# Warming TensorE ahead of the own blocks, and reordering ScalarE and VectorE in the pair stage and the tail of a hybrid RWKV and sparse attention block

### What does this kernel compute?

```python
h = rms_norm(x, norm_mix_pre)
z = h @ w_in                          # split in r, zw, k, v, za, zg | q, k, v, qi, ki, wi
# RWKV group: z mixed with the row before, z + (z_prev - z) * mu
decay = exp(-exp(-softplus(-(w0 + tanh(zw) @ w2)) - 0.5))
a, g = sigmoid(a0 + za @ a2), sigmoid(zg) @ g2
kk = k * k_k;  kk = kk / max(sqrt(sum(kk * kk)), 1e-12)     # per head
k = k * (1 + (a - 1) * k_a)
# recurrence over time with (r, decay, k, v, kk, a), group norm, bonus, times g
# attention group: scores of an index, its 256 best keys per query, softmax over them
x = x + rms_norm(concat(rwkv, attention) @ w_out, norm_mix_post)
x = x + rms_norm(relu(rms_norm(x, norm_ffn_pre) @ w_ffn1) ** 2 @ w_ffn2, norm_ffn_post)
x = x + rms_norm((p @ w_ple) * sigmoid(rms_norm(x, norm_ple_pre) @ w_ple_gate), norm_ple_post)
```

### What was edited?

- Opening: TensorE runs eight matmuls of 384 columns, whose result is not used, once the first square on VectorE is there. Then it sums the eight squares of the second half in one go, and only then multiplies the first own block. The sums of the first half stand together behind the ninth own block. The scaling of the own columns is shared by ScalarE and VectorE. The shifted eviction of the second bank moves behind the scaling of the other half.
- Pair stage: ScalarE squares the next pair's keys before it rounds the next block and copies the values, and the copy of the values moves behind the root. GpSimd's sum for v and ScalarE's second scaling for it become one operation of VectorE. VectorE multiplies by `k_k` in the same operation as by the norm. Two search steps stand between the root and the scan in place of three, and 14 remaining steps stand ahead of the block inversion in place of 12, so that 4 follow it in place of 2.
- Tail: one more unit is rounded and split ahead of the second norm's squares and root; the p input is rounded two units later. The last sigmoid and product are cut in two, and VectorE takes the last squares.

```diff
-BITS_BEFORE_BLOCKS = 12
+BITS_BEFORE_BLOCKS = 14
...
-                    for q in (V_T, A_F, KB0, KB1):
+                    for q in (A_F, KB0, KB1, V_T):
...
-            def first_gates(p):
+            def root_kk(p):
                 act.wait_ge(norms_kk, p + 1)
                 act.activation(norms, ps_a[:, 0:QUARTER], ACT.Sqrt).then_inc(rooted_kk, 1)
+
+            def first_gates(p):
                 act.wait_ge(low_rate, p + 1)
                 act.activation(rate, ps_w[:, :], ACT.Sigmoid, bias=pars[:, p, W0:W0 + 1]).then_inc(gates, 1)
                 act.wait_ge(low_a, p + 1)
...
                 act.activation(fac[:, V_T, :], zv[:, 0:SEQ], ACT.Copy, scale=pars[:, p, MU_V:MU_V + 1]).then_inc(v_scaled, 1)
-                act.wait_ge(v_scaled, 2 * p + 1)
-                act.activation(zv[:, 1:], zv[:, 1:], ACT.Copy, scale=less[:, p, MU_V:MU_V + 1]).then_inc(v_scaled, 1)
...
-            act.wait_ge(gain_loaded, 16)
-            for b in range(KB):
-                if b % 2 == 0:
-                    square(1, b)
+            for b in range(0, KB, 2):
+                square(1, b)
+                if b == 0:
+                    act.wait_ge(gain_loaded, 16)
                 gain_own(b)
             take_root(0, 1)
             for b in range(KB):
...
             for n in range(HEADS):
                 relu(n)
             copy_and_round(PAIR0 + 1)
+            square_kk(0)
             for p in range(PAIRS):
-                square_kk(p)
                 if p:
                     copy_lower(p - 1)
+                root_kk(p)
+                if p:
+                    copy(PAIR0 + 2 * p + 1)
                 first_gates(p)
                 mix_rate(p)
                 exponentials(p)
...
                 scale_v(p)
                 copy_gate(p)

-                act.wait_ge(multiplied, PAIR0 + 2 * p + 4)
-                round_w(PAIR0 + 2 * p + 5)
-                copy(PAIR0 + 2 * p + 3)
+                if p + 1 < PAIRS:
+                    square_kk(p + 1)
+                    round_w(PAIR0 + 2 * p + 5)
             copy_lower(PAIRS - 1)
+            copy_and_round(AK0 + 1)
             for f in range(AK0 + 2, AV0):
                 copy_and_round(f)
             for f in range(AV0 + RING, FULLS):
...
...
-            def mix_v(p):
-                v = fac[:, V_T, :]
-                pool.wait_ge(v_scaled, 2 * p + 2)
-                pool.tensor_tensor(v, zv[:, 1:], v, ALU.add).then_inc(v_mixed, 1)
...
             for p in range(PAIRS):
                 remainder_w(PAIR0 + 2 * p + 4)
                 remainder_w(PAIR0 + 2 * p + 5)
-                mix_v(p)
...
             pe.wait_ge(consts_set, 1)
+
+            pe.wait_ge(other_squared[1], 1)
+            for _ in range(8):
+                pe.matmul(ps_a[:, 0:BVEC], kept.ones[:, :], squares[1][1][:, 0:BVEC], start=True, stop=True)
+            for b in range(KB):
+                sum_squares(1, b)
             wait_own(0)
             for b in range(KB):
-                pe.wait_ge(h_own_ready, b + 1)
+                pe.wait_ge((h_own_ready, other_h_own_ready)[b % 2], b // 2 + 1)
                 last = own_part(0, b)
-                if b == KB - 1:
-                    last.then_inc(own_multiplied, 1)
-                sum_squares(1, b)
+            last.then_inc(own_multiplied, 1)
             multiply_own(1)
             multiply_own(2, [(1, functools.partial(spread_norm, 0, 1))])
             multiply_own(3, [(4, spread_bias)])
-            for j in range(4, 7):
+            for j in range(4, 9):
                 multiply_own(j)
-            for n in range(NH):
-                multiply_own(7 + n, [(KB // 2 - 1 + b, functools.partial(sum_squares, 0, KB // 2 * n + b)) for b in range(KB // 2)])
+            for b in range(KB):
+                sum_squares(0, b)
             multiply_own(9)
             multiply_own(10, [(0, functools.partial(spread_norm, 1, 0))])
...
+            def gain_own(b):
+                dve.tensor_scalar(h_own[:, b, :], x_at[:, 1, b, HALF - SHIFTED:], gain[:, b:b + 1], None, ALU.mult).then_inc(other_h_own_ready, 1)
+
...
-                dve.tensor_scalar(kk, k, pars[:, p, K_K:K_K + 1], None, ALU.mult).then_inc(kk_ready, 1)
-                dve.wait_ge(kk_ready, p + 1)
+
+            def mix_v(p):
+                v = fac[:, V_T, :]
+                dve.wait_ge(v_scaled, p + 1)
+                dve.scalar_tensor_tensor(v, zv[:, 1:], less[:, p, MU_V:MU_V + 1], v, ALU.mult, ALU.add).then_inc(v_mixed, 1)
...
             for b in range(1, KB, 2):
                 square(1, b)
+                if b == 1:
+                    dve.wait_ge(gain_loaded, 16)
+                gain_own(b)
             invert(0, 1)
-            dve.wait_ge(gain_loaded, 16)
-            dve.wait_ge(h_own_ready, KB)
+            dve.wait_ge(h_own_ready, KB // 2)
+            dve.wait_ge(other_h_own_ready, KB // 2)
...
             invert(1, 0)
-            evict_shifted(1, slice(3, QI0))
             dve.wait_ge(spread, 2)
             for b in range(KB):
                 scale(1, 0, b)
+            evict_shifted(1, slice(3, QI0))
             for b in range(KB):
                 remainder_h(1, 0, b)
...
-            first_left = 5 * PAIRS - 2
+            first_left = 4 * PAIRS - 2
             for p in range(PAIRS):
                 dve.wait_ge(rooted_kk, p + 1)
                 link(dve.tensor_scalar(norms, norms, 1e-12, None, ALU.max))
                 dve.reciprocal(norms, norms).then_inc(kk_inverted, 1)
-                for n in range(3):
+                for n in range(2):
                     find_bit(dve, link, kept, compared, next(bits))
                 dve.wait_ge(gates, 2 * p + 1)
                 dve.tensor_tensor_scan(csum, keep, rate, 0.0, ALU.mult, ALU.add).then_inc(rates, 1)
                 dve.wait_ge(kk_spread, p + 1)
-                dve.tensor_tensor(kk, kk, ps_w[:, :], ALU.mult).then_inc(kk_normed, 1)
+                dve.scalar_tensor_tensor(kk, k, pars[:, p, K_K:K_K + 1], ps_w[:, :], ALU.mult, ALU.mult).then_inc(kk_normed, 1)
...
                 dve.wait_ge(factors, p + 1)
                 if p + 1 < PAIRS:
                     mix_k(p + 1)
+                mix_v(p)
+                if p + 1 < PAIRS:
                     find_bit(dve, link, kept, compared, next(bits))
                     find_bit(dve, link, kept, compared, next(bits))
...
                 take_root(2 * i)
                 round_unit(at["ple", 0, 0] + WR - 2 if i else 1)
                 round_h(i)
+                round_unit(at["ple", 0, 0] + WR - 1 if i else 2)
                 for n in range(NH):
                     square(2 * i + 1, n, x[:, cut[n]])
                 take_root(2 * i + 1)
-                if i:
-                    round_unit(at["ple", 0, 0] + WR - 1)

             norm_pair(0, [(tail.mixed, NH + n + 1) for n in range(NH)])
-            round_unit(2)
-            act.wait_ge(p_loaded, 16)
-            act.activation(p_hi[:, :, :], p_raw[:, :, :], ACT.Copy).then_inc(p_rounded, 1)
             for u, (what, j, g) in enumerate(TAIL_UNITS):

-                if what != "ple" and u != LAST_DOWN:
+                if u == 2:
+                    act.wait_ge(p_loaded, 16)
+                    act.activation(p_hi[:, :, :], p_raw[:, :, :], ACT.Copy).then_inc(p_rounded, 1)
+                if what != "ple" and u not in (1, LAST_DOWN):
                     round_unit(u + WR - 1)
                 if what == "down" and g == 0 and j == FF_GROUPS - 2:
                     act.wait_ge(f_turned, FF_GROUPS)
...
                     act.wait_ge(multiplied, u + 1)
                     act.wait_ge(inverted, 2)
                     act.activation(sq[:, j % 2, :], up[:, j % 2, :], ACT.Relu, scale=inv[:, 1:2]).then_inc(relued, 1)
+                if u == 1:
+                    round_unit(u + WR - 1)
                 if what == "ple":
                     norm_pair(1, [(multiplied, FFN_ENDS[n] + 1) for n in range(NH)])
-                if what == "gate" and g == 1:
+                if (what, j, g) == ("gate", 0, 1):
                     act.wait_ge(multiplied, u + 1)
                     act.wait_ge(inverted, 4)
                     act.activation(gate[:, cut[j]], acc[j], ACT.Sigmoid, scale=inv[:, 3:4]).then_inc(gated, 1)
-                    if j == NH - 1:
-                        act.activation(root[:, 3:4], kept.eps[:, :], ACT.Sqrt)
-                    act.wait_ge(y_ready, j + 1)
+                    act.wait_ge(y_ready, 1)
                     square(4, j, gate[:, cut[j]])
-            take_root(4)
+                if (what, j, g) == ("gate", 1, 1):
+                    act.wait_ge(multiplied, u + 1)
+                    for c in pieces:
+                        act.activation(gate[:, cut[j]][:, c], acc[j][:, c], ACT.Sigmoid, scale=inv[:, 3:4]).then_inc(gated, 1)
+                    act.activation(root[:, 3:4], kept.eps[:, :], ACT.Sqrt)
+            act.wait_ge(means, 4 + 1)
+            act.wait_ge(last_squared, 1)
```

(39 more changed lines are left out.)

### What did one profiled run look like?

How to read it: one execution, slowest core, us unless ns; L and a number is a source line. 1 busy time by engine, 2 the same in 40 slices (tenths; PEclk the granted TensorE clock), 3 DMA queues, 4 the chain that set the end, 5 groups by cost and what they waited for, 6 DMA issues and landing times. The chain is left out here.

```text
span 615.9 us, 13848 instructions; the slowest of 8 cores (607.5 to 615.9 us)
## 1 busy us (share of the span) xinstructions
PE 558.4 (91%) x5888; PEld 428.6 (70%) x5888; DVE 425.4 (69%) x765; ACT 288.5 (47%) x403; POOL 77.9 (13%) x74
## 2 busy tenths in 40 slices
PE   0999999997979799999989999999989879999994
PEld 0689885674747568888757778778765458888872
DVE  1098257796868789939546667667735588999975
ACT  2144164675646455110324434443334477787764
POOL 0003311222130404121010011111010000000000
PEclk9999999997979899999999999999999999999998
DMA  8976711015153250770340232433065699999900
GB/s 229 306 235 146 201 36 35 34 35 153 38 156 65 88 128 35 194 259 7 62 137 4 71 126 88 138 139 106 3 221 180 223 325 345 348 346 347 341 32 35
DMA packets 54381, 92.35 MB, mean 150 GB/s; under 512 B 17008, under 2 KB 37552, under 8 KB 49968
## 3 DMA queue, kind: packets, MB, share of 16 engines
q1 hardware_dynamic: 54032, 90.42, 47.0%
q10 hardware_dynamic: 288, 1.05, 0.6%
HBM read 79.39 MB, written 12.06 MB: 148 GB/s over the span
## 5 line engine op out<-in xcount | busy, mean ns | idle before, releaser
L140 PE MATMUL acc<-h_hi,w_hi 128*128 128x512 f32 x224 | 92.9, 415 | 0.0
L141 PE MATMUL acc<-h_hi,w_lo 128*128 128x512 f32 x224 | 89.5, 400 | 0.0
L142 PE MATMUL acc<-h_lo,w_hi 128*128 128x512 f32 x224 | 89.3, 399 | 0.0
L588 POOL TENSOR_TENSOR w_lo<-w_raw,w_hi 128x1024 fp32r<-128x1024 f32 x17 | 45.6, 2680 | 182.7 <-ACT w_hi L421 182.7
L140 PEld LDWEIGHTS acc<-h_hi,w_hi 128*128 128x128 f32 x224 | 43.2, 193 | 19.9 <-issue 11.6
L142 PEld LDWEIGHTS acc<-h_lo,w_hi 128*128 128x128 f32 x224 | 43.3, 194 | 9.6
L141 PEld LDWEIGHTS acc<-h_hi,w_lo 128*128 128x128 f32 x224 | 43.4, 194 | 8.1
L1906 DVE TENSOR_TENSOR w_lo<-x_then_keys_and_values,w_hi 128x2048 fp32r<-128x2048 f32 x15 | 34.1, 2289 | 5.6 <-ACT w_hi L1788 5.6
L630 PE MATMUL acc<-h_own_then_shifted_key,bias_then_factors 128*128 128x128 f32 (+1 forms) x112 | 20.8, 326 | 15.4 <-DMA bias_then_factors<-w_in 15.4
L421 ACT ACTIVATE w_hi<-w_raw 128x1024 fp32r<-128x1024 f32 x17 | 18.0, 1057 | 31.7 <-PE acc L142 31.7
L1788 ACT ACTIVATE w_hi<-x_then_keys_and_values 128x2048 fp32r<-128x2048 f32 x15 | 28.7, 1910 | 4.0 <-PE ps_side_then_acc L142 3.2
(11 more groups left out here) (355 smaller groups left out, 1394.2 us busy)
## 6 DMA issues: line engine op xcount, KB each, us to landing
w_units<-w_units SPq DMA_DIRECT2D x17, 1024.0 KB, 11.3
x_then_keys_and_values<-w_units SPq DMA_DIRECT2D x16, 1024.0 KB, 11.7
w_raw<-w_in SPq DMA_DIRECT2D x23, 512.0 KB, 4.9
rwkv_factors<-bias_then_factors SPq DMA_DIRECT2D x16, 512.0 KB, 5.5
work_then_factors<-rwkv_factors SPq DMA_DIRECT2D x32, 256.0 KB, 3.9
w_units<-w_units SPq DMA_DIRECT2D x8, 512.0 KB, 4.5
x_then_keys_and_values<-w_units SPq DMA_DIRECT2D x8, 512.0 KB, 5.5
bias_then_factors<-w_in SPq DMA_DIRECT2D x7, 512.0 KB, 6.3
```

The costliest lines, as they stand in the source:

```text
L140: pe.matmul(out, a_hi, b_hi, start=first, stop=False)
L141: pe.matmul(out, a_lo, b_hi, start=False, stop=False)
L142: return pe.matmul(out, a_hi, b_lo, start=False, stop=last)
L588: pool.tensor_tensor(w_lo[:, f % RING, :], raw_of(f), w_hi[:, f % RING, :].bitcast(F32), ALU.subtract).then_inc(w_split, 1)
```

### How long did it take before?

| | |
|---|---|
| time, median of 3 runs | 618.49 us (617.21 to 632.31) |
| the profiled execution | 617.5 us, span of its slowest core 615.9 us |
| busy on that core | PE 558.4 us (91%), DVE 425.4 (69%), ACT 288.5 (47%), POOL 77.9 (13%) |
| TensorE's first matmul | after 15.4 us of waiting for the first own block's DMA |
| DMA | 92.35 MB, mean 150 GB/s |

### Faster or slower?

New time over old: 0.9635, so faster.

The changed kernel takes 595.27 us (median of 4 runs, 594.37 to 596.33). Against the kernel before on the same chip the ratio is 0.9635, 95% interval 0.960 to 0.967: 3.65% faster. The ratios leave disturbed runs out; the kernel before then lies at 617 to 620 us in all comparisons. The profiled execution has a span of 594.2 us on its slowest core, against 615.9 before.

A forecast was written before the change was run, and what follows sets the result against it. TensorE was taken to set the time, so the forecast counted what leaves its stream: pair stage 19.5 + opening 2 + tail 3 - VectorE's extra bits 1 = 23.5 us, giving 595 us, range 588 to 605.

The forecast's parts named there:

- The main term: Pair stage: TensorE's three waits for the squares and the slower work behind them go, 12.6 + 6.9 = 19.5 us.
- The reason given for the wait: Pair stage: ScalarE makes the next keys' squares only after the next values block's matmul, a rounding and a copy; 12.6 us.
- The pair stage, 19.5 us: Pair stage: three waits for squares, 12.6 us, and slowed work behind them, 6.9 us, were to go.
- Its second term: Pair stage: from the sums to the low-rank products, each wait adds 2.3 us behind it, three times, 6.9 us.
- The opening, 2 us: Opening: gain of about 4 us, of which some 2 go again to the first full block's wait for the shifted eviction.
- the warming: Opening: after eight warming matmuls, 64 sums (some 3 us fast) and 16 own matmuls (2.6 us) end near 22 us.
- The tail, 3 us: Tail: TensorE's two waits for remainders, 1.5 and 1.6 us, should go, a gain of 3 us.
- VectorE's extra bits, minus 1 us: Behind the block inversion: VectorE keeps two more search bits, some 3.4 us, for which 1 us is taken off.
- The feared rival, VectorE pacing the pairs: Pair stage: VectorE paces pairs as slowly as before, only opening and tail gain; 613 us, within 2%, chance 0.07.

### Why was the prediction right in size and wrong in a reason?

Forecast were 595 us, 588 to 605; measured were 595.27 us. The main term and its size were right, but that the total agrees to 0.3 us is luck: by the terms below the two slowest spans lie 21.7 us apart, 1.8 us less than the 23.5 us forecast, while the medians of the times lie 23.2 us apart.

**The main cause.** The kernel before let TensorE wait three times, 4.2 us each, for the squares of the next pair's keys on ScalarE. They were late because ScalarE first had to copy the values, the copy waited 4.86 us for GpSimd's mix of v, and GpSimd took a weight block's remainder (2.38 us) ahead of that mix (2.35 us). Each wait also left TensorE at its lower clock for the work behind it. The chain was the same at each of the three waits and on all eight cores (the copy waited 4.85 to 4.86 us). The change removes it twice over: the squares no longer stand behind the copy, and the mix is on VectorE. Either one is enough, the second as far as it was tested, with VectorE's other changes beside it. With ScalarE's order alone the kernel before took 600.44 us and its pair stage 129.0 us, as with the whole change; with the order put back and the mix left on VectorE the changed kernel took 594.74 us, no more than with both; with only GpSimd's two instructions swapped it took 605.12 us, against 618.5 us.

**The reason given for the wait: wrong in one step.** The prediction had the squares late because they came "only after the matmul of the next values block has ended, then a rounding and a copy". That order costs nothing by itself: rounding, copy and squares end 0.2 us before TensorE wants them, once the copy need not wait for GpSimd. The missed step stood in ScalarE's timeline, in the bracket behind the copy (4.86 us, for GpSimd). The size was right all the same, as the wait was read from TensorE's side, and both readings remove all of it.

**The pair stage, 19.5 us: measured 19.7 us** on the slowest cores (148.8 to 129.1 us), and 17.1 us on the least affected one. The three waits were the 12.6 us that the forecast took. Its second term, 2.3 us more behind each wait for the lower clock, was 2.1 to 2.3 us on three cores and 1.3 to 1.6 us on the other five; the granted clock of the three slices is 0.7, 0.7 and 0.8. That the clock is the reason is shown: with the waits filled by unused matmuls the slow stretch was gone on all cores and 7.0 us came back on the slowest core's count (148.8 to 141.8 us), 5.4 us by the medians of the times (618.6 to 613.2 us). The Trainium skill, TensorE: Matmul & The Clock Gate, HAM oscillation, describes this pattern, a wait for data after which the matmuls run at the lower clock and pay again; the trace agrees, with the granted clock at 0.50 in the 5 us behind the wait.

**The opening, 2 us: 1.2 us on the slowest cores, some 3 us by medians, and not by the warming.** Over eight cores the first full block starts 2.3 us sooner than in the kernel before (54.6 to 52.3 us), and putting the old opening back makes it start 3.0 us later (55.3 us) and the kernel take 2.9 us more. The step that failed is the warming. Without the eight warming matmuls the time is 596.11 us (ratio 0.964 against 0.9635, no difference beyond the noise) and the first full block starts no later (51.4 us; 52.3 and 51.3 us in two runs with them): the 64 sums run slower, but they need not stand behind 6.8 us of unused matmuls. So the gain comes from the opening's other changes (the sums in one go, the shared scaling, the moved eviction), which were not told apart. The forecast had the first own block's matmuls end near 22 us; on the slowest core they began at 18.4 us, as the 64 sums took 1.9 us and not 3. More was then given back than forecast. As forecast, TensorE waits 1.6 us ahead of the first full block, and the eviction moved behind the scalings ends just before it starts (54.10 and 54.20 us). Not forecast was a wait of 2.8 us for an own block's DMA (seven of these loads take 11.0 us to land at the median, against 6.3 us before), with the granted clock at 0.72 from 39 to 45 us behind it.

**The tail, 3 us: measured 1.2 us,** by the starts of the same matmuls (0.3 + 0.5 + 0.4 us), and the same within 0.1 us when cores are compared whose clock is alike. The forecast had both waits for remainders go with nothing in their place. One (1.5 us) went, and the first wait for the squared relu fell from 2.4 to 1.7 us. But VectorE now splits two units (4.5 us) ahead of the second squared relu, and TensorE waits 2.1 us there, where it did not wait before. The other wait (1.6 us) became one of 1.1 us for the next unit's remainder. This is read from the two traces; no run changed the tail alone.

**VectorE's extra bits, minus 1 us: nothing.** VectorE ended the selection at 279.3 us, and TensorE's last value product began at 285.4 us, so it stayed off the path. The forecast left out that VectorE had idled 10.1 us ahead of the block inversion in the kernel before, for the DMA of the lower blocks; in the changed kernel that wait is gone (0.3 us). With ScalarE's order alone it was still there, and VectorE ended around TensorE's last value product. The feared rival, VectorE pacing the pairs, did not come: the pair stage takes 129.0 us with and without the work moved to it.

The sum: 1.2 + 19.7 - 0.4 (heads stage) + 1.2 = 21.7 us between the two slowest spans, against 23.5 us forecast. The -0.4 us are no effect of the change: nothing in that stage was changed, and it took 182.2 to 184.3 us on the eight cores before and 182.8 to 184.8 us after.

### What carries over to other kernels?

When an engine waits, follow the chain behind the releaser through the other engines' brackets until one is found that was busy all along; here swapping two calls on the least busy engine (GpSimd, 13% busy) was worth 13 us. Count the clock with each wait of TensorE: here 4.2 us of idling cost up to 2.3 us more. A new instruction on GpSimd should not fall beside VectorE's critical operations, and a warming of TensorE should be tried against none. Terms of 1 to 3 us are better read from the starts of the same matmuls on all cores than from the time of the slowest one, which here also holds up to 5.7 us of difference between cores in a stage that nothing changed.

### What did the runs show of the hardware?

- The cost of the lower clock behind the same wait differs between cores of one run: 4.94 to 5.15 us to the low-rank products on cores 0, 3 and 6, and 4.15 to 4.42 us on the other five, against 2.84 us without a wait. Core 1 had a granted clock of 0.50 until 3.7 us behind the end of its second wait and 1.00 from 3.9 us on; core 0 had 0.50 until 5.0 us behind its own, and 1.00 from 5.2 us on.
- Shorter waits did it too, on some cores: behind TensorE's wait of 2.4 us for the first squared relu, in the kernel before, the granted clock was 0.50 (505.4 to 508.7 us on core 0) on four cores, and the feed-forward up to the first gate unit took 57.6 us on these, against 56.0 us on the other four, which stayed at 1.00. In the changed kernel it was two cores, behind the wait of 2.1 us (57.4 against 55.7 us).
- VectorE's products of 128x512 elements took 0.68 us alone and 2.82 to 2.90 us beside a GpSimd operation that took 2.6 to 3.0 us itself. The Trainium skill, SBUF — State Buffer, Who interferes with whom, has VectorE's operations with two inputs in SBUF and GpSimd's reads contend for one pair of ports, held for a whole instruction. The trace agrees: what was 0.68 us grew to about the other's length.
- In the opening, the same 32 sums took 1.93 us without the warming and 1.06 us with it, while the granted clock is shown at 1.00 for both; the durations tell more there than that row.
